# Two groups of fp32 products with the identity become TensorE transposes in a hybrid decoder trunk

## The chip, the cores and the metric

One core of one Trainium2 chip runs the whole kernel in one launch. The metric is the device time of that core in microseconds (us), as a median of several executions. The engines are TensorE (PE for its products, PEld for its weight loads), VectorE (DVE), ScalarE (ACT), GpSimd (POOL) and the DMA queues of SyncE (SP).

## What is computed

A residual stream x of 256 tokens by 1024 channels, all in float32, goes through two layers and a last norm. Each layer is a half-step feed-forward (FFN), a mixer, and another half-step FFN. The first mixer is gated DeltaNet heads beside short gated convolutions, the second is sliding-window attention.

```
def reference(x, ...):
    for li in range(2):
        x = x + 0.5 * swiglu(rmsnorm(x, ffn1_norm[li]), ...)
        h = rmsnorm(x, mix_norm[li])
        x = x + (hybrid_gdn_shortconv(h, ...) if li == 0 else sliding_window_attention(h, ...))
        x = x + 0.5 * swiglu(rmsnorm(x, ffn2_norm[li]), ...)
    return rmsnorm(x, final_norm)

def swiglu(x, w_gate, w_up, w_down):
    return (silu(x @ w_gate) * (x @ w_up)) @ w_down
```

In the DeltaNet part each head and each chunk needs the solution of a lower triangular system with a unit diagonal, `sol = triangular_solve(m, rhs)`. The kernel gets it from an inverse that it builds by doubling the size of the inverted blocks.

## The kernel before

The stages run in the order FFN 0, hybrid mixer, FFN 1, FFN 2, attention, FFN 3. Weights come as 160 chunks of 1 MB, in a ring of three buffers. For every chunk SP loads `raw` (L309), ScalarE rounds it to `w_hi` (L317), VectorE subtracts to get the remainder `w_lo` (L329, or by halves L350), and TensorE forms three products per tile: high by high (L358), high weights by low data (L359), low weights by high data (L363). All eight PSUM banks are written out by hand: GATE, UP, ACC (four banks), AUX, AUX2. Every engine's queue is a fixed program, and semaphores join them: `lo_split` tells TensorE that a chunk is split, `w_used` tells VectorE and ScalarE that its products are done.

x is held transposed, as `xT` (channels on the partitions). In FFN 0 to 2 and the mixers the output comes out transposed as well and is added to `xT` by VectorE. FFN 3 is the last one, and its down projection (`down_chunk` with `final`, L699) puts tokens on the partitions, in the four ACC banks. So the residual x has to be in these banks, with tokens on the partitions, before the first down chunk adds to it. This is the loop at L724 to L728: 16 matmuls of one 128x128 tile of `xT` each against `ident`, four tiles to a bank, where the first of a bank opens it and none closes it. On TensorE's queue it stands behind the UP chunk of group 0 and ahead of `norm_ss` (L410), which sums the squares that VectorE has added up (L508, L510, L512). VectorE takes the variance from `norm_ss` (L519, L521), ScalarE the root (L527), and then come the gate (L631), its silu (L589), the product on GpSimd (L676), `act` (L638), its high part (L599) and its remainder `act_lo` (L643), for which the first down chunk waits.

The inverse of the delta rule lives in two forms, `inv` in banks ACC 2 and 3, and its transpose `inv_t` in banks ACC 0 and 1. VectorE makes the first `inv_t` (L1102, L1104) in SBUF. The phase "start" of `hyb_tensor_phase` then brings it into PSUM: 8 matmuls (L903) of `inv_t` against the identity give `inv`, which ScalarE copies to SBUF bank by bank (L1177), and 8 matmuls (L908) of the identity against `inv_t` give `inv_t` unturned. Five levels of products then add to these banks ("left", L918, and "right", L929 and L934), spread over the projection chunks 6 to 10 of the mixer by the table `HYB_PLAN`. Each level needs a mask product of VectorE (L1106, L1117) ahead of it.

The kernel also holds real transposes, made by `nc.tensor.transpose`: of the input (L2039), of v and k in the mixer (L958, L962), and of probabilities and outputs in the attention (L1566, L1568, L1590).

Of the kernel before, what the change touches and what calls it, by code (L numbers as in the profile page):

```python
# [67 lines left out]
def trunk(nc, t, out):  # L68
# [24 lines left out]
    with ExitStack() as ctx:  # L93
# [204 lines left out]
        def number(ch):  # L298
            return ch[0] + RING * ch[1]

        def slot(ch):
            return ch[0] % RING
# [51 lines left out]
        def product(out_ap, s, wcols, mv_hi, mv_lo, start, stop=False, part=None):  # L354


            if part != 1:
                nc.tensor.matmul(out_ap, w_hi[s][:, wcols], mv_hi, start=start, stop=False, skip_group_check=True)  # L358
                i = nc.tensor.matmul(out_ap, w_hi[s][:, wcols], mv_lo, start=False, stop=False,  # L359
                                     skip_group_check=True)  # L360
            if part == 0:
                return i
            return nc.tensor.matmul(out_ap, w_lo[s][:, wcols], mv_hi, start=False, stop=stop,  # L363
                                    skip_group_check=True)
# [40 lines left out]
        def norm_ss(pe, n, columns=False):  # L405

            pe.wait_ge(sq_summed, n + 1)
            if n:
                pe.wait_ge(var_ready, n)
            last = nc.tensor.matmul(AUX[:, 0:SEQ], mean_ones[:], sq[:, 0, 0:SEQ], start=True, stop=True)  # L410
            for b in range(TB if columns else 0):
                last = nc.tensor.matmul(AUX[:, SEQ + b:SEQ + b + 1], sq[:, 0, b * P:(b + 1) * P],
                                        mean_ones[:, 0:1],
                                        start=True, stop=True)
            last.then_inc(ss_ready, 1)
# [264 lines left out]
        def ffn_tensor(pe, f, n):  # L680
            c0 = first[f"ffn{f}"]
            final = f == 3


            def down_chunk(ch, g, done=None, opens=False):
                pe.wait_ge(lo_split, number(ch) + 1)
                pe.wait_ge(act_ready, NG * f + g + 1)
                s = slot(ch)
                a_hi, a_lo = (last_hi, last_lo) if isinstance(g, int) and g == NG - 1 else (act_hi[:], act_lo[:])
                if final:  # L690

                    for b in range(TB):
                        for half in range(2):
                            for k in range(HG):
                                tok = slice(b * P, (b + 1) * P)
                                cols = slice(k * D + half * 512, k * D + (half + 1) * 512)
                                o = ACC[2 * b + half][:]
                                for st, mv in ((a_hi, w_hi), (a_lo, w_hi), (a_hi, w_lo)):
                                    last = nc.tensor.matmul(o, st[:, k, tok], mv[s][:, cols], start=False,  # L699
                                                            stop=False, skip_group_check=True)  # L700
                            if done is not None and (b, half) != (TB - 1, 1):
                                last.then_inc(done, 1)
                else:
                    for dt in range(KT):
                        for k in range(HG):
                            last = product(ACC[dt // 2][:, (dt % 2) * SEQ:(dt % 2 + 1) * SEQ], s,
                                           slice(k * D + dt * P, k * D + (dt + 1) * P),
                                           a_hi[:, k, :], a_lo[:, k, :], start=(opens and dt % 2 + k == 0))
                        if done is not None and dt % 2 and dt < KT - 1:
                            last.then_inc(done, 1)  # L710
                last.then_inc(w_used, 1)

            column_chunk(pe, (c0, 0), GATE, h_hi, h_lo, (h_ready, PAIRS * n))
            if f == 0:

                pe.wait_ge(vec_loaded, 16 * 6)
                nc.tensor.transpose(AUX2[:, 0:NVEC], vec_rows[:], ident[0:NVEC, 0:NVEC]).then_inc(vec_turned, 1)

            column_chunk(pe, (c0 + 1, 0), UP, h_hi, h_lo, early=(lo_half_split, n + 1))
            if f == 0:  # L720
                pe.wait_ge(vec_ready, 2)

            if final:
                for b in range(TB):  # L724
                    for kt in range(KT):
                        nc.tensor.matmul(ACC[2 * b + kt // 4][:, (kt % 4) * P:(kt % 4 + 1) * P],
                                         xT[:, kt, b * P:(b + 1) * P], ident, start=(kt % 4 == 0), stop=False,
                                         skip_group_check=True)  # L728

            def group(i):  # L730
                pe.wait_ge(gate_read, i + (NG * f + 1))
                column_chunk(pe, (c0 + 2, i), GATE, h_hi, h_lo)
                pe.wait_ge(up_read, i + (NG * f + 1))
                column_chunk(pe, (c0 + 3, i), UP, h_hi, h_lo)
                down_chunk((c0 + 4, i), i)

            norm_ss(pe, n)
            column_chunk(pe, (c0 + 2, 0), AUX2, h_hi, h_lo, early=(first_lo_half, 2) if f == 0 else None)
            pe.wait_ge(var_step, n + 1)
            column_chunk(pe, (c0 + 3, 0), AUX, h_hi, h_lo)  # L740
            down_chunk((c0 + 4, 0), 0, opens=not final)
            with pe.Fori(1, NG - 1) as i:
                group(i)
            down_chunk((c0 + FFN_CHUNKS - 1, 0), NG - 1, done=fin_acc if final else acc_done)
# [27 lines left out]
        def one(ap, b, h):  # L772
            n = b * HEADS + h
            return ap[:, n * P:(n + 1) * P]

        def head(ap, h):
            return ap[:, h * P:(h + 1) * P]
# [76 lines left out]
        def hyb_tensor_phase(pe, name):  # L854
# [41 lines left out]
            if name == "start":  # L896

                pe.wait_ge(inverse_t_ready, 1)
                pe.wait_ge(gates_raised, 1)
                pe.wait_ge(rows_exp, 1)  # L900
                for b in range(TB):
                    for h in range(HEADS):
                        i = mm(head(ACC[2 + b], h), one(inv_t, b, h), ident, start=(h == 0), stop=False,  # L903
                               skip_group_check=True)
                    i.then_inc(inverse_added, 1)
                for b in range(TB):
                    for h in range(HEADS):
                        mm(head(ACC[b], h), ident, one(inv_t, b, h), start=(h == 0), stop=False,  # L908
                           skip_group_check=True)
# [11 lines left out]
            if name[:5] == "right":  # L921

                n = int(name[5:])
                for b in range(TB):
# [3 lines left out]
                    for h in range(HEADS):  # L928
                        i = mm(head(ACC[2 + b], h), one(inv_t, b, h), one(prod, b, h), start=False, stop=False,  # L929
                               skip_group_check=True)  # L930
                    i.then_inc(inverse_added, 1)
                for b in range(TB):
                    for h in range(HEADS):
                        i = mm(head(ACC[b], h), one(prod, b, h), one(inv_t, b, h), start=False, stop=False,  # L934
                               skip_group_check=True)
# [24 lines left out]
            if name == "k_turn":  # L960
# [6 lines left out]
                for b in range(TB):  # L967
                    for h in range(HEADS):
                        n = b * HEADS + h
                        mm(AUX2[:, n:n + 1], tokens(kq_sq, b, h), o_par[:, 1:2], start=(n == 0), stop=False,  # L970
                           skip_group_check=True)
# [28 lines left out]
            if name == "solve1":  # L1000

                pe.wait_ge(qg_ready, 1)
                for h in range(HEADS):
                    mm(head(ACC[3], h), head(state, h), head(qg_t, h), start=(h == 0), stop=False,
                       skip_group_check=True)
# [4 lines left out]
            if name == "out1":  # L1010
                pe.wait_ge(y_copied, 2)
                for h in range(HEADS):
                    i = mm(head(ACC[3], h), one(y_tok, 1, h), one(attn, 1, h), start=False, stop=True,
                           skip_group_check=True)
                i.then_inc(o_ready, 1)
            if name[:5] == "o_sum":
# [5 lines left out]
                for h in range(HEADS):  # L1022
                    n = b * HEADS + h
                    i = mm(AUX2[:, n:n + 1], sq[:, 2 + b, h * P:(h + 1) * P], o_par[:, 0:1], start=False, stop=True,
                           skip_group_check=True)
# [192 lines left out]
        def hyb_tensor(pe, n):  # L1218
            c = first["hyb_in"]
            pe.wait_ge(rest_loaded, 16 * 5)  # L1220
            for m in range(HYB_IN):
                if m >= 4:
                    pe.wait_ge(hyb_evacuated, m - 3 if m < 6 else m - 1)
                halfway = HYB_PLAN.get((m, 0), [])

                def between():
                    if m == 1:
                        norm_ss(pe, n)
                    for x in halfway:
                        hyb_tensor_phase(pe, x)  # L1230

                column_chunk(pe, (c + m, 0), hyb_bank(m), h_hi, h_lo,
                             (h_ready, PAIRS * n) if m == 0 else None, between if m else None,
                             (lo_half_split, n + 1) if m == 1 else None)
                for x in HYB_PLAN.get((m, 1), []):
                    hyb_tensor_phase(pe, x)
# [783 lines left out]
        def _(pe):  # L2020
# [20 lines left out]
            for n, (kind, f) in enumerate(stages):  # L2041
                if n == 0:
                    pe.wait_ge(vec_ready, 1)
                    pe.wait_ge(set_up, 3)
                if kind == "ffn":
                    ffn_tensor(pe, f, n)
                elif kind == "hyb":
                    hyb_tensor(pe, n)
                else:
                    swa_tensor(pe, n)  # L2050
# [26 lines left out]
```

## Time and profile before

| | us |
|---|---|
| median of 3 runs | 1016.62 |
| lowest and highest of them | 1014.83, 1018.36 |
| the profiled execution | 1014.88 |
| its span in the trace | 1013.1 |

Outside the span lie 1.8 us of the profiled execution. TensorE is busy for 98% of the span, VectorE for 61%, ScalarE for 47%, GpSimd for 7%. The stages by the trace: the hybrid mixer from about 196 to 360 us, the attention from about 726 to 813 us, FFN 3 from there to the end.

### The profile page before, as it was taken

How to read it: one execution, taken by the hardware profiler on the slowest of the kernel's cores; microseconds unless marked ns; L12 is line 12 of the kernel's file. 1: busy time of each engine (PE TensorE's matmuls, PEld its weight loads, DVE VectorE, ACT ScalarE, POOL GpSimd, SP SyncE). 2: the span in 40 equal slices, each digit the busy share in tenths (PEclk: the TensorE clock that was granted, in tenths of full speed). 3: DMA queues.
4: the chain of work that ended last, by engine and by line, in shares of the span. 5: the costliest groups of instructions: out<-in, count | busy, mean ns of one | idle time of the engine just before them, and what ended most of it. 6: DMA issues, size and time to landing. Idle time of an engine off the chain costs nothing.

```text
span 1013.1 us, 19786 instructions
## 1 busy us (share of the span) xinstructions
PE 996.4 (98%) x8318; PEld 976.6 (96%) x8318; DVE 621.3 (61%) x649; ACT 476.7 (47%) x525; POOL 70.3 (7%) x63
## 2 busy tenths in 40 slices
PE   9999999999999999999999999999999999999997
PEld 8999999989999999999999999999998999999996
DVE  6655555789754386555548655555789476545553
ACT  7544343654543265343446543443647274443442
POOL 0101010100000001010010101010100001010100
PEclk9999999999999999999999999999999999999999
DMA  8765656543332156656555655657451255555651
GB/s 288 251 207 167 206 180 196 165 152 100 123 124 66 63 183 196 203 190 191 198 198 163 220 186 189 205 167 234 157 180 43 84 167 179 196 198 181 200 186 42
DMA packets 136307, 172.80 MB, mean 171 GB/s; under 512 B 4309, under 2 KB 123850, under 8 KB 136266
## 3 DMA queue, kind: packets, MB, share of 16 engines
q1 hardware_dynamic: 135792, 171.63, 51.9%
q8 instruction: 31, 0.51, 0.2%
q10 hardware_dynamic: 474, 0.58, 0.2%
q14 instruction: 10, 0.08, 0.0%
HBM read 171.15 MB, written 1.05 MB: 170 GB/s over the span
## 4 chain that ended last, share of the span: by engine, by line
PE 91%; DVE 5%; ACT 2%; issue 1%; DMA 0%; DVEq 0%; POOLq 0%; POOL 0%; SPq 0%; ACTq 0%
PE bank L358 25%; PE bank L359 25%; PE bank L363 25%; PE bank L699 6%; PE bank L1490 2%; DVE w_lo L329 1%; ACT w_hi L317 1%; PE bank L934 1%; PE bank L918 1%; PE bank L929 1%; DVE work L1333 1%; DMA work<-in_x 0%; PE bank L1550 0%; PE bank L1581 0%; PE bank L1580 0%
## 5 line engine op out<-in xcount | busy, mean ns | idle before, releaser
L329 DVE TENSOR_TENSOR w_lo<-raw,w_hi 128x2048 fp32r<-128x2048 f32 x152 | 349.8, 2301 | 187.7 <-ACT w_hi L317 187.7
L358 PE MATMUL bank<-h_hi_rest,w_hi 128*128 128x256 f32 x1428 | 394.1, 278 | 0.4 <-DVE h_lo_rest L479 0.4
L359 PE MATMUL bank<-h_lo_rest,w_hi 128*128 128x256 f32 x1428 | 392.8, 277 | 0.0
L363 PE MATMUL bank<-h_hi_rest,w_lo 128*128 128x256 f32 x1428 | 385.2, 277 | 0.0
L317 ACT ACTIVATE w_hi<-raw 128x2048 fp32r<-128x2048 f32 x159 | 303.0, 1910 | 150.0 <-PE bank L363 139.6
L358 PEld LDWEIGHTS bank<-h_hi_rest,w_hi 128*128 128x128 f32 x1428 | 268.3, 188 | 1.2 <-DVE h_lo_rest L479 1.0
L359 PEld LDWEIGHTS bank<-h_lo_rest,w_hi 128*128 128x128 f32 x1428 | 268.2, 188 | 0.0
L363 PEld LDWEIGHTS bank<-h_hi_rest,w_lo 128*128 128x128 f32 x1428 | 264.0, 188 | 0.0
L358 PE MATMUL bank<-act_hi,w_hi 128*128 128x256 f32 x480 | 132.6, 276 | 0.0
L359 PE MATMUL bank<-act_lo,w_hi 128*128 128x256 f32 x480 | 132.6, 276 | 0.0
L363 PE MATMUL bank<-act_hi,w_lo 128*128 128x256 f32 x480 | 132.6, 276 | 0.0
L676 POOL TENSOR_TENSOR silu_r<-silu,work 128x512 f32<-128x512 f32 x44 | 60.2, 1369 | 774.3 <-ACT silu L589 774.3
L589 ACT ACTIVATE silu<-gate 128x512 f32<-128x512 f32 x44 | 27.9, 634 | 145.6 <-DVE gate L631 145.6
L358 PEld LDWEIGHTS bank<-act_hi,w_hi 128*128 128x128 f32 x480 | 90.2, 188 | 0.1
L359 PEld LDWEIGHTS bank<-act_lo,w_hi 128*128 128x128 f32 x480 | 90.1, 188 | 0.0
L363 PEld LDWEIGHTS bank<-act_hi,w_lo 128*128 128x128 f32 x480 | 90.1, 188 | 0.0
L599 ACT ACTIVATE act_hi<-act 128x512 fp32r<-128x512 f32 x40 | 25.4, 634 | 131.7 <-PE bank L363 86.2
L643 DVE TENSOR_TENSOR act_lo<-act,act_hi 128x512 fp32r<-128x512 f32 x40 | 27.7, 692 | 62.7 <-ACT act_hi L599 62.7
L358 PE MATMUL bank<-h_hi_first,w_hi 128*128 128x256 f32 x204 | 60.4, 297 | 4.3 <-DVE w_lo L350 2.2
L363 PE MATMUL bank<-h_hi_first,w_lo 128*128 128x256 f32 x204 | 56.9, 279 | 0.0
L359 PE MATMUL bank<-h_lo_first,w_hi 128*128 128x256 f32 x204 | 56.1, 276 | 0.0
L358 PE MATMUL bank<-m_hi,w_hi 128*128 128x256 f32 (+1 forms) x200 | 55.8, 286 | 0.0
(284 smaller groups left out, 1264.8 us busy)
## 6 DMA issues: line engine op xcount, KB each, us to landing
raw<-in_ffn_w_up SPq DMA_DIRECT2D x44, 1024.0 KB, 5.3
raw<-in_ffn_w_down SPq DMA_DIRECT2D x44, 1024.0 KB, 4.9
raw<-in_ffn_w_gate SPq DMA_DIRECT2D x43, 1024.0 KB, 5.4
raw<-in_hyb_w_in SPq DMA_DIRECT2D x14, 1024.0 KB, 5.4
raw<-in_swa_w_qkv SPq DMA_DIRECT2D x6, 1024.0 KB, 5.2
raw<-in_hyb_w_out SPq DMA_DIRECT2D x4, 1024.0 KB, 5.1
raw<-in_swa_w_o SPq DMA_DIRECT2D x4, 1024.0 KB, 5.2
raw<-in_ffn_w_gate SPq DMA_DIRECT2D x2, 512.0 KB, 6.9
```

The costliest lines, as they stand in the source:

```text
L317: nc.scalar.activation(w_hi[slot(ch)][:], raw[:, slot(ch), :], ACT.Copy).then_inc(hi_split, 1)
L329: nc.vector.tensor_tensor(w_lo[slot(ch)][:], raw[:, slot(ch), :], w_hi[slot(ch)][:].bitcast(F32), ALU.subtract).then_inc(lo_split, 1)
L358: nc.tensor.matmul(out_ap, w_hi[s][:, wcols], mv_hi, start=start, stop=False, skip_group_check=True)
L359: i = nc.tensor.matmul(out_ap, w_hi[s][:, wcols], mv_lo, start=False, stop=False, skip_group_check=True)
L363: return nc.tensor.matmul(out_ap, w_lo[s][:, wcols], mv_hi, start=False, stop=stop, skip_group_check=True)
L589: nc.scalar.activation(silu[:], gate[:], ACT.Silu).then_inc(silu_ready, 1)
L599: nc.scalar.activation(hi.rearrange("p a b -> p (a b)"), act[:], ACT.Copy) \
L643: nc.vector.tensor_tensor(lo.rearrange("p a b -> p (a b)"), act[:], hi.rearrange("p a b -> p (a b)").bitcast(F32), ALU.subtract).then_inc( ...
L676: nc.gpsimd.tensor_tensor(silu_r[:].rearrange("p (a s) -> p a s", a=2), silu[:].rearrange("p (a s) -> p a s", a=2), over_rows(rstd_half[:] ...
L699: last = nc.tensor.matmul(o, st[:, k, tok], mv[s][:, cols], start=False, stop=False, skip_group_check=True)
L918: i = mm(head((AUX, AUX2)[b], h), one(step_m[n % 2], b, h), one(inv, b, h), start=True, stop=True)
L1490: i = mm(bk[:, b * CW:(b + 1) * CW], st[kt][:, b * P:(b + 1) * P], mv[s][:, kt * CW:(kt + 1) * CW], start=(start and n_pass == 0), stop=(s ...
```

## The change

Both groups of matmuls get the flag `is_transpose=True`. Their operands, their order, the banks they write, the start and stop flags and all semaphores stay as they are, and no engine has an instruction more or less in its program, nor one in another place. The 8 matmuls at L908, which turn nothing, stay products.

```diff
                     for kt in range(KT):
                         nc.tensor.matmul(ACC[2 * b + kt // 4][:, (kt % 4) * P:(kt % 4 + 1) * P],
                                          xT[:, kt, b * P:(b + 1) * P], ident, start=(kt % 4 == 0), stop=False,
-                                         skip_group_check=True)
+                                         is_transpose=True, skip_group_check=True)
...
                     for h in range(HEADS):
                         i = mm(head(ACC[2 + b], h), one(inv_t, b, h), ident, start=(h == 0), stop=False,
-                               skip_group_check=True)
+                               is_transpose=True, skip_group_check=True)
                     i.then_inc(inverse_added, 1)
```

## Rows read from the trace of the kernel before

**Rows 1.** The page: span, busy time of each engine, granted TensorE clock by slices.

```profile
span 1013.1 us, 19786 instructions
...
PE 996.4 (98%) x8318; PEld 976.6 (96%) x8318; DVE 621.3 (61%) x649; ACT 476.7 (47%) x525; POOL 70.3 (7%) x63
...
PEclk9999999999999999999999999999999999999999
```

**Rows 2.** The page: the chain that ended last, share of the span by engine.

```profile
PE 91%; DVE 5%; ACT 2%; issue 1%; DMA 0%; DVEq 0%; POOLq 0%; POOL 0%; SPq 0%; ACTq 0%
```

**Rows 3.** Waits of TensorE: who waited for whom, us in total, times, longest.

```profile
PE bank L358 <- DVE w_lo L350: 2.2, 2, 1.1
...
PE bank L1550 <- DVE work L1776: 1.6, 1, 1.6
...
PE bank L903 <- DVE work L1104: 0.8, 1, 0.8
```

**Rows 4.** The chain in order of time: start us, us, what; products and down chunk.

```profile
240.66 2.05 PE bank L903 x16
242.71 1.79 PE bank L908 x16
...
833.04 3.57 PE bank L726 x32
...
848.19 5.49 PE bank L699 x24
```

**Rows 5.** The chain in order of time: three runs of transposes in existing code.

```profile
302.72 1.02 PE bank L958 x8
...
790.19 0.88 PE bank L1566 x8
791.07 0.44 PE bank L1568 x4
```

**Rows 6.** TensorE groups by form: xcount, busy us, mean ns, idle before.

```profile
L1566 PE MATMUL bank<-kon,work 128*128 128x128 f32 x32 | 4.2, 276 | 0.3 <-DVE work L1755 0.3
...
L726 PE MATMUL bank<-kon,xT 128*128 128x128 f32 x32 | 3.7, 275 | 0.0
```

**Rows 7.** Timeline, TensorE, 789.8 to 795 us: from transposes to fp32 products.

```profile
792.88 0.60 PE L1590 MATMUL bank<-kon,work 128*128 128x128 f32 x4
793.41 0.43 PE L1579 MATMUL bank<-work 128*128 128x64 f32 x2
```

**Rows 8.** Timeline, 818 to 860 us: the norm of FFN 3 around L726.

```profile
832.46 0.42 DVE L512 TENSOR_TENSOR sq<-sq 128x256 f32<-128x256 f32 x1
...
832.80 2.28 DVE L329 TENSOR_TENSOR w_lo<-raw,w_hi 128x2048 fp32r<-128x2048 f32 x1
...
833.32 1.92 ACT L317 ACTIVATE w_hi<-raw 128x2048 fp32r<-128x2048 f32 x1 [3.74 <-DMA raw<-in_ffn_w_down]
...
836.45 0.60 PE L410 MATMUL bank<-sq,mean_ones 128*128 128x256 f32 x2
...
837.08 0.42 DVE L519 TENSOR_SCALAR var<-bank 128x256 f32<-128x256 f32 x1 [2.00 <-PE bank L410]
...
845.52 0.69 DVE L643 TENSOR_TENSOR act_lo<-act,act_hi 128x512 fp32r<-128x512 f32 x1 [0.70 <-ACT act_hi L599]
```

**Rows 9.** Timeline, 239 to 275 us: the first inverse and the second level.

```profile
239.38 1.23 DVE L1104 TENSOR_TENSOR work<-kon,work 128x1024 f32<-128x1024 f32 x1
...
251.39 1.22 DVE L1117 TENSOR_TENSOR work<-work,kon 128x1024 f32<-128x1024 f32 x1
...
257.97 1.95 PE L918 MATMUL bank<-work 128*128 128x128 f32 x16
```

**Rows 10.** Windows: stretch, its us, busy us and count by engine, PEclk, DMA.

```profile
790.10:791.50 1.40, 1.40 (x14) 1.27 (x13) 1.40 (x2) 0.00 (x0) 0.00 (x0) 1.00 0.00 0
...
1011.00:1013.00 2.00, 0.00 (x0) 0.00 (x0) 0.00 (x0) 0.00 (x0) 0.00 (x0) 0.50 0.61 233
```

**Rows 11.** The chain in order of time: the input's transposes at the start.

```profile
5.96 2.13 PE bank L2039 x8
```

## The prediction

> **What bounds the kernel now.** I read the page first. TensorE is busy for 996.4 of 1013.1 us, and its granted clock stands in the highest tenth in all 40 slices [rows 1]. The chain of work that ended last is TensorE for 91% [rows 2]; the rest is a few hand-overs through VectorE and ScalarE at the seams between stages. The waits of TensorE say the same from the other side: its 12 groups of waits add up to about 11 us, the longest being the first split halves at two stage starts, a wait in the attention for a copy of VectorE, and 0.8 us ahead of L903, where TensorE waits for the first inverse [rows 3]. So time taken off TensorE's queue is time taken off the kernel, unless one of these waits stands right behind it and grows. Both edited places lie on the chain: L903 with L908 behind it, and L726 [rows 4].
>
> **What a product with the identity costs.** The program has 16 matmuls at L726 and the trace has 32 records of them [rows 6]: each fp32 product runs as two passes. The 32 take 3.57 us in the chain [rows 4], which is 0.112 a pass and 0.223 a product. L908, the same kind of product, gives 1.79 us for 8, or 0.224 [rows 4]. The mean of 275 ns in the groups is the length of one record, and the next one starts well before it ends, so I don't multiply by it; the pace in the chain is the price.
>
> **What a transpose costs.** The attention has fp32 transposes of the same shape, with the identity as the second operand. There L1566 is 32 matmuls in the program and 32 records in the trace [rows 6], one pass each. Eight take 0.88 us and the next four 0.44 [rows 5]: 0.110 each. The eight of L958 in the mixer take 1.02, or 0.128 each, with the change to the products behind them in it [rows 5]. I take 0.110 for one in a run, and price the change separately. Four transposes that start at 792.88 would by that pace be done at 793.32, and the fp32 product behind them starts at 793.41 [rows 7]: 0.09 us for the change to a product. In today's program there is no such gap behind L726, since L410 is of the same kind. I charge 0.08 at each of the two places.
>
> **The residual in FFN 3.** 16 x (0.223 - 0.110) = 1.81, less 0.08 = 1.73 us off TensorE's queue. What could take it back is behind it. Next on the queue is L410, which needs the sum of squares. VectorE finishes that at 832.46 + 0.42 = 832.88 [rows 8], just when L726 begins, so it is long there when L410 comes 1.73 us early, at about 834.7. L410 takes 0.60, and its result is there at about 835.3. VectorE is then at the split of a chunk until 832.80 + 2.28 = 835.08 [rows 8]. It is free 0.2 us before the result, so the variance (L519, now at 837.08) moves up by the whole 1.73. This is the tightest place of the change. ScalarE, which takes the root later, is done with its split at 833.32 + 1.92 = 835.24 [rows 8], more than two us before it is asked. From the variance on, the chain root, gate, silu, GpSimd, `act`, `act_lo` runs on work that TensorE doesn't feed; it now ends at 845.52 + 0.69 = 846.21 [rows 8], and the first down chunk begins at 848.19 [rows 4]. The cover is 2.0 us, and both ends move up together. If the variance could not move at all, 2.0 us would still cover the 1.73. So the term holds from either end of this doubt: 1.73 us. All loads behind it are released by splits, which follow TensorE in turn.
>
> **The first inverse in the mixer.** 8 x (0.223 - 0.110) = 0.90, less 0.08 = 0.82 us. Before L903 TensorE waits for VectorE's L1104 (239.38 + 1.23 = 240.61) [rows 3, 9], and no edit moves that; the gain lies after the wait. Behind it stand L908, which needs nothing new, and projection chunk 6. VectorE works without a pause there, so its queue does not move up while TensorE does, and the question is who needs it next. The second level's mask (L1117) is ready at 251.39 + 1.22 = 252.61, and the products that need it start at 257.97 [rows 9]: 5.4 us of room for a shift of 0.82. ScalarE's copies of `inv` follow TensorE and come earlier. From there to the end of the mixer no wait of TensorE is in the trace. The waits that do come later (stage starts and attention) are at the ends of chains that begin with TensorE's own last products, so they move along and don't grow. The term is 0.82 us.
>
> **The sum.** 1.73 + 0.82 = 2.55 us, or 0.25%. From both sides: if a transpose with accumulation flags ran at L958's 0.128, the sum would be 24 x 0.095 = 2.3; if the change between kinds cost nothing, 2.7. Against the profiled execution it gives 1014.88 - 2.55 = 1012.3. That execution was 1.7 us below the median of the runs, so for a median I take 1016.62 - 2.55 = 1014.1, and say 1014.0.
>
> The Trainium skill, TensorE: Matmul & The Clock Gate, section Terms, says of the transpose mode that it is four times faster for FP32. By that rule a transpose would take a quarter of 0.223, an estimate of 0.056 us, and the sum would be 24 x 0.167 = 4.0 us. The measured ratio is 2.0 (0.223 to 0.110), so the trace does not agree, and I go by the trace.
>
> **The rivals.** *Faster transposes than the rows show.* In the trace every pass of a 128-row weight load comes at 0.11 us whatever streams behind it. If the transpose were bound by something that is absent in the two new places, each could take half of that, 0.055: 24 x 0.168 = 4.0 us, 1012.6 by the median. Against it: the runs of L958, L1566 and L1590 lie in three surroundings and keep the pace.
>
> *The flag does nothing here.* The old transposes come out of another call, without the open accumulation group. If the flag on these left two passes, the time would stay at 1016.6. A weaker form is that one of the two gains is swallowed: 1015.8 without the residual's part, if VectorE's split ran late and the down chunk had no cover, 1014.9 without the inverse's.
>
> *Slower: the clock falls behind the transposes.* At the start of the kernel the transposes of the input take 2.13 us for 8 [rows 11], 0.266 each, 2.4 times the later pace, and TensorE stays slow to at least 8.1 us. If TensorE fell to the lower of its two clock levels (0.50 of 2.4 GHz, which the trace shows only at the idle end [rows 10]) behind each run of transposes, for the 8 us that the start shows at least, it would lose 4 us at each place: 8 - 2.55 = 5.5 us slower, 1022.1 by the median. It decides from 5.1 us at half clock in all, since such a stretch loses half its length. Against it: a stretch with 12 transposes in a row has a granted clock of 1.00 [rows 10], and TensorE is full before and behind both new runs.
>
> The Trainium skill, same page, Part 4 on the PE-mode transpose, states that the full clock does not engage for the transpose mode, which is the rule that speaks against this change. The granted clock of 1.00 over twelve transposes says it does not bite on runs as short as these.
>
> **How the numbers follow.** The forecast (both terms, 2.3 to 2.7 us) gets 0.86, the faster transpose 0.03, no effect or half of it 0.08, the clock 0.03. About 0.3% (3 us) is what a measurement of this kernel can tell from no change. The forecast's 0.25% lies just inside that bound, and the runs before spread over 3.5 us, so the medians can put it on either side: of its 0.86 I give 0.35 to faster, 0.50 to the same and 0.01 to slower. With the rivals, faster is 0.35 + 0.03 = 0.38, same 0.50 + 0.08 = 0.58, slower 0.01 + 0.03 = 0.04. For the range I take the forecast of 1014.0 with the spread of such medians, about 2.3 us to each side, and let the upper end reach to the case of no effect; the faster transpose and the half effects lie inside: 1011.7 to 1016.6.
>
> **What would show it right or wrong.** In the changed kernel's profile L726 must have 16 records and take about 1.8 us, L903 8 records and 0.9. L410 must start 1.7 us earlier behind the start of L726, and L519 with it: if L519 is later than 0.2 us behind L410's end, the split of VectorE was in its way. TensorE's waits must be the same groups with the same lengths. The distance from L903's start to L726's start must be 0.8 us shorter, and from L726's start to the end 1.7. The granted clock must stay at 1.00 behind both places. I am wrong if a transpose takes other than 0.11 us, or if a wait of TensorE has grown by what the pass count gave.

## The result and the profile after

The changed kernel takes 1011.71 us (11 runs, 1011.37 to 1013.33) beside 1015.06 us for the kernel before (11 runs, 1014.62 to 1018.36): a ratio of 0.9966 with a 95% interval of 0.9956 to 0.9975. That is 3.35 us, or 0.34%, faster, with 0.25% to 0.44% in the interval. The forecast was 2.55 us (0.25%) and 1014.0 us, with more chance on "within 0.3%" than on "faster".

The page of the changed kernel:

```profile
span 1009.7 us, 19738 instructions
...
PE 992.4 (98%) x8294; PEld 972.7 (96%) x8294; DVE 621.7 (62%) x649; ACT 476.0 (47%) x525; POOL 70.5 (7%) x63
...
PE 91%; DVE 5%; ACT 2%; issue 1%; DMA 0%; DVEq 0%; POOLq 0%; POOL 0%; SPq 0%; ACTq 0%
```

TensorE has 8294 records in place of 8318 [rows 1]: the 24 passes are gone, and with the 24 weight loads they make the 48 instructions that the span lost. The shares of the chain are those of [rows 2]. The kernel is bound as it was.

The chain in order of time, of the changed kernel (start us, us, what):

```profile
240.51 1.09 PE bank L903 x8
241.60 1.79 PE bank L908 x16
246.14 1.78 PE bank L918 x16
...
831.66 1.75 PE bank L726 x16
833.41 0.43 PE bank L410 x2
844.81 5.49 PE bank L699 x24
```

The same view of the kernel before, two rows that [rows 4] left out:

```profile
247.25 1.78 PE bank L918 x16
...
836.61 0.43 PE bank L410 x2
```

From these rows and [rows 4] the gain comes apart. L903 to L918 took 247.25 - 240.66 = 6.59 us and now takes 246.14 - 240.51 = 5.63: 0.96 off. L726 went from 3.57 to 1.75: 1.82 off. L410 to L699 went from 848.19 - 836.61 = 11.58 to 844.81 - 833.41 = 11.40: 0.18 off, in a stretch that the change doesn't touch. Together 2.96. The spans differ by 3.4; the other 0.4 us is 0.15 ahead of L903, which is the start of the kernel, and 0.3 between L918 and L726 less what the rounding takes. Those 0.3 are scatter: L918 to L726 is 585.79 us in the first trace of the kernel before, 585.48 in a second one (`e8_before`, below), and 585.52 and 585.48 in two of the changed kernel. Most of them lie in the products between 806 and 820 us, whose pace differs between the two traces of the kernel before (shown further down).

Two of the distances that the prediction asked for came out longer than it said: L903's start to L726's start is 1.23 us shorter (0.8 were forecast; 0.96 are the transposes and 0.27 this scatter), and L726's start to the end is 2.0 us shorter (1.7 were forecast).

The tight place, in the timeline of the changed kernel:

```profile
831.42 2.28 DVE L329 TENSOR_TENSOR w_lo<-raw,w_hi 128x2048 fp32r<-128x2048 f32 x1
...
833.25 0.60 PE L410 MATMUL bank<-sq,mean_ones 128*128 128x256 f32 x2
...
833.88 0.42 DVE L519 TENSOR_SCALAR var<-bank 128x256 f32<-128x256 f32 x1 [0.18 <-PE bank L410]
...
842.32 0.69 DVE L643 TENSOR_TENSOR act_lo<-act,act_hi 128x512 fp32r<-128x512 f32 x1 [0.70 <-ACT act_hi L599]
```

VectorE's split ends at 833.70, L410 at 833.85, and L519 starts at 833.88 with 0.18 us of idle time ahead of it, put down to L410. So VectorE was free just in time, as in the forecast, and `act_lo` (843.01) keeps 1.8 us ahead of the down chunk.

The waits of TensorE after:

```profile
PE bank L358 <- DVE w_lo L350: 2.3, 2, 1.1
...
PE bank L903 <- DVE work L1104: 0.8, 1, 0.8
```

These two are those of [rows 3] to 0.1 us, and all twelve groups are still there. Four of the others differ by 0.2 to 0.3 us from the first trace of the kernel before, two of them (L1566 and L358 behind `h_lo_rest`) by as much as its second trace does (0.6 us each in both). No wait took the place of what was removed.

### The profile page after: what moved, and what is told of

Read it like the earlier page. It is cut to its first block, busy times and chain, and to the rows that moved or that the text cites. A ratio compares the mean times of both kernels' runs of the same rounds, so it can differ in the third digit from the quotient of the medians.

```text
span 1009.7 us, 19738 instructions
## 1 busy us (share of the span) xinstructions
PE 992.4 (98%) x8294; PEld 972.7 (96%) x8294; DVE 621.7 (62%) x649; ACT 476.0 (47%) x525; POOL 70.5 (7%) x63
## 4 chain that ended last, share of the span: by engine, by line
PE 91%; DVE 5%; ACT 2%; issue 1%; DMA 0%; DVEq 0%; POOLq 0%; POOL 0%; SPq 0%; ACTq 0%
PE bank L358 25%; PE bank L359 25%; PE bank L363 25%; PE bank L699 6%; PE bank L1490 2%; DVE w_lo L329 1%; ACT w_hi L317 1%; PE bank L934 1%; PE bank L929 1%; PE bank L918 1%; DVE work L1333 1%; DMA work<-in_x 0%; PE bank L1550 0%; DVE work L1761 0%; ACT work L1675 0%
## 5 line engine op out<-in xcount | busy, mean ns | idle before, releaser
L358 PE MATMUL bank<-h_hi_rest,w_hi 128*128 128x256 f32 x1428 | 393.9, 278 | 0.6 <-DVE h_lo_rest L479 0.6
L358 PEld LDWEIGHTS bank<-h_hi_rest,w_hi 128*128 128x128 f32 x1428 | 268.2, 188 | 1.4 <-DVE h_lo_rest L479 1.2
L358 PE MATMUL bank<-act_hi,w_hi 128*128 128x256 f32 x480 | 132.6, 276 | 0.0
L589 ACT ACTIVATE silu<-gate 128x512 f32<-128x512 f32 x44 | 27.8, 632 | 145.5 <-DVE gate L631 145.5
L358 PEld LDWEIGHTS bank<-act_hi,w_hi 128*128 128x128 f32 x480 | 90.1, 188 | 0.0
L358 PE MATMUL bank<-h_hi_first,w_hi 128*128 128x256 f32 x204 | 60.6, 298 | 4.4 <-DVE w_lo L350 2.3
L358 PE MATMUL bank<-m_hi,w_hi 128*128 128x256 f32 (+1 forms) x200 | 55.5, 285 | 0.0
```

The source lines that it names most:

```text
L589: nc.scalar.activation(silu[:], gate[:], ACT.Silu).then_inc(silu_ready, 1)
```

## Experiments

Three readings are compared. A: only the passes count, with no charge for going from a transpose to a product. B: what follows the transposes also gets faster. C: the prediction's sum.

### One half at a time, and both again

`e1_ffn` has only the first hunk of the diff, `e2_inv` only the second, `e3_both` is the changed kernel.

> Only the residual of FFN 3 is transposed, the first inverse stays a product. Theory A (passes alone, no charge for the change of kind): L726 takes 1.75 us in place of 3.57, 1.8 us faster than before. Theory B (the products behind the transposes also run faster, as they did by 0.18 us in the changed kernel): 2.0 us or more faster, with L410 to L699 taking 11.4 us and not 11.6. Theory C (the prediction, with a charge of 0.08 for the change of kind): 1.73 us.

> Only the first inverse is transposed, FFN 3 keeps its products. Theory A: 0.96 us faster than before, all of it between the starts of L903 and L918. Theory B: more than 1.1 us, with a shift that goes on growing behind L918. Theory C: 0.82 us.

> The changed kernel once more, beside its two halves on one chip. If the halves add up: the sum of e1_ffn and e2_inv, 2.8 us by theory A, 2.55 by C. By theory B 3.3 us again. In its trace the stretches of products at 0.118 us a piece between 806 and 820 us, and their absence behind L410, come back only if they belong to the change (B); by A they lie elsewhere than in the first trace of the changed kernel.

All were compared with 26 runs of the kernel before, of median 1014.95.

| kernel | median us | lowest | ratio, 95% interval | L903 to L918, less | L726 | L410 to L699 |
|---|---|---|---|---|---|---|
| before | 1014.95 | 1014.33 | | | 3.57 | 11.58 |
| e1_ffn | 1012.82 | 1012.35 | 0.9979, 0.9970 to 0.9988 | 0 | 1.75 | 11.40 |
| e2_inv | 1015.06 | 1013.55 | 0.9997, 0.9988 to 1.0006 | 0.87 | 3.57 | 11.58 |
| e3_both | 1011.73 | 1011.52 | 0.9970, 0.9959 to 0.9981 | 0.96 | 1.75 | 11.40 |

The residual alone is worth 2.1 us by the medians and 2.0 by its trace (1.82 + 0.18). The inverse alone is not to be seen in its median: the interval reaches from 1.2 us faster to 0.6 slower. Its trace shows the pass count all the same:

```profile
240.88 1.09 PE bank L903 x8
241.98 1.79 PE bank L908 x16
246.60 1.78 PE bank L918 x16
```

Taken by the lowest runs, the halves are 2.0 and 0.8 and both together 2.8. The halves add up. A holds for the passes. B holds for 0.18 us behind L726; behind L903 nothing got faster. L410 to L699 is 11.40 with the transposes in both traces of the changed kernel and in `e1_ffn`. The 0.87 of `e2_inv` is the same 0.96 at L903, less 0.08 us that the products of projection chunk 6 behind L908 took longer (4.62 us from L908 to L918, and 4.54 in `e3_both`), at the same code.

### The price of a transpose and the clock behind many

The loop over the residual is written 16 times in a row into the same banks, on transposes and on products.

```diff
-                for b in range(TB):
+                for b in [b for _ in range(16) for b in range(TB)]:
                     for kt in range(KT):
```

> The changed kernel with the group of 16 transposes in FFN 3 written 16 times in a row into the same banks, 256 transposes. Passes alone: 15 x 1.76 = 26.4 us more than the changed kernel, granted clock 1.00 throughout. If transposes let the clock fall: after some of them the granted clock stands at 0.50, each then takes 0.2 us or more, and the products behind them start slowly too; up to 50 us more.

> The kernel before with its 16 products in FFN 3 written 16 times in a row, 256 products, 512 passes. Passes alone: 15 x 3.57 = 53.6 us more than before, so that a product costs 0.223 and, with the run of 256 transposes beside it, the ratio of the two is 2.03. By a ratio of four the transposes would take 13 us.

The chain of `e5_turns_x16`:

```profile
833.48 27.95 PE bank L726 x256
861.42 0.43 PE bank L410 x2
```

The chain of `e6_products_x16`:

```profile
832.77 57.17 PE bank L726 x512
889.94 0.43 PE bank L410 x2
```

A transpose is 27.95 / 256 = 0.109 us and a product 57.17 / 256 = 0.223, a ratio of 2.05. The factor of four that the Trainium skill states (TensorE: Matmul & The Clock Gate, section Terms) does not show here: each pass has its own weight load of 128 rows, and the pace is one such load and pass in 0.11 us for both kinds. One execution of each took 1039.50 and 1068.02 us. The first is 27.8 us above the changed kernel and not 26.4, since in that execution the clock fell once in the mixer, 520 us earlier, as told below.

The windows of `e5_turns_x16` (stretch, its us, busy us and count of PE, PEld, DVE, ACT, POOL, granted clock, DMA):

```profile
833.00:845.00 12.00, 12.00 (x113) 12.00 (x112) 2.52 (x2) 1.95 (x1) 0.00 (x0) 1.00 0.54 180
845.00:861.00 16.00, 16.00 (x149) 16.00 (x148) 0.00 (x0) 0.00 (x0) 0.00 (x0) 1.00 0.00 1
```

The granted clock stays at 1.00, the 2.4 GHz level, through 28 us in which TensorE does nothing but transposes. The rule of the Trainium skill, same page, Part 4, that the full clock does not engage for the transpose mode, is not what these fp32 transposes do: a clock that is already at the full level was kept. Whether a low clock would rise behind transposes alone, no run here shows. The slower rival falls for the two new places.

### How much VectorE would let through

`e7_four_turns` keeps 4 of the 16 transposes, one to a bank, so that three quarters of the residual are missing from the output.

```diff
-                    for kt in range(KT):
+                    for kt in (0, 4):
```

> The changed kernel with only 4 of the 16 transposes in FFN 3, one to a bank; the other three quarters of the residual are left out of the output. TensorE comes to L410 1.3 us earlier still, while VectorE is at its split for longer than that. The prediction's reading: the variance moves up by only 0.15 us, act_lo ends at about 842.9 by the clock of the changed kernel's trace, TensorE reaches the down chunk at 843.5, so nothing is lost and the kernel is 1.3 us faster than the changed one (about 4.2 faster than before). Rival: the late variance holds the down chunk, the gain is 0.3 us or less and a wait of TensorE stands at L699.

Its timeline:

```profile
831.62 2.28 DVE L329 TENSOR_TENSOR w_lo<-raw,w_hi 128x2048 fp32r<-128x2048 f32 x1
...
832.14 0.60 PE L410 MATMUL bank<-sq,mean_ones 128*128 128x256 f32 x2
...
833.83 0.42 DVE L519 TENSOR_SCALAR var<-bank 128x256 f32<-128x256 f32 x1
...
842.25 0.69 DVE L643 TENSOR_TENSOR act_lo<-act,act_hi 128x512 fp32r<-128x512 f32 x1 [0.70 <-ACT act_hi L599]
...
843.55 0.39 PE L699 MATMUL bank<-w_hi,act_hi 128*128 128x512 f32 x1
```

L410 ends at 832.74, and the variance starts only at 833.83, when VectorE is done with its split. The variance is held for 1.1 us, and it costs nothing: `act_lo` ends at 842.94, 0.6 us before the down chunk. L410 to L699 is 11.41, as behind all 16 transposes, and L726 is 0.44 us. The median is 1011.03 (4 runs), only 0.7 us under that of the changed kernel, where 1.3 were expected; the lowest is 1010.19, 1.2 us under the lowest of the changed kernel, and the spans differ by 1.1 (1008.6 and 1009.7). The forecast's reading of the cover holds. From the 0.6 us that are left I estimate the next limit, which no run tried: beyond about 0.6 us more, VectorE's split order would decide.

### What makes the 0.18 us behind L726

`e8_before` is the kernel before again. `e9_turns_x2` writes the 16 transposes twice, so that they take the time of the 16 products.

> The kernel before, unchanged, for a second trace. If the stretches of products at 0.118 us (806 to 820 us and 837 to 843 us in its first trace) are scatter, they lie elsewhere now and its span differs from 1013.1 by a few tenths; if they belong to the kernel, they come back in the same places.

> The changed kernel with the 16 transposes of FFN 3 written twice, so that TensorE spends there the time of the 16 products of before (3.5 us). The way from L410 to L699 took 11.58 us behind the products of before and 11.40 behind the transposes. If the kind of instruction makes the 0.18, it is 11.40 here; if the length of the stretch (and so what the products behind it meet) makes it, 11.58. In time: 1.75 us more than the changed kernel by the first, 1.93 by the second.

`e8_before` took 1015.03 us, with a span of 1013.2, and has 11.58 from L410 to L699 once more. `e9_turns_x2` takes 1013.98 us (10 runs, ratio 0.9986, 0.9977 to 0.9996). That is 2.3 us above the changed kernel by the medians, 2.0 by the lowest runs, where 1.75 or 1.93 were expected; with this scatter the times don't choose between the two readings, and the chain has to:

```profile
833.86 3.49 PE bank L726 x32
837.35 0.43 PE bank L410 x2
848.75 3.43 PE bank L699 x15
```

848.75 - 837.35 = 11.40. So the length of the stretch doesn't make the difference.

The stretch from 806 to 820 us answered otherwise. The kernel before in its first trace, and in `e8_before` (stretch, its us, busy us and count by engine, granted clock, DMA):

```profile
806.00:820.00 14.00, 14.00 (x122) 14.00 (x121) 8.83 (x13) 8.30 (x12) 0.00 (x0) 1.00 0.20 63
```

```profile
806.00:820.00 14.00, 14.00 (x126) 14.00 (x125) 9.00 (x14) 8.28 (x12) 0.00 (x0) 1.00 0.21 68
```

The slow stretch of the first trace, 0.118 us from one product to the next, ran at 0.113 in the second, with the same kernel and the same clock. `e4_turn_back` and `e11_turn_back_2` (below), also one kernel, differ there in the same way. So a difference of this size can be scatter between executions. Behind L410 it was not: the 0.118 us came back in each of the three traces with 16 products there, and in none of the others.

The windows of 6 us behind L410, of the kernel before:

```profile
837.00:843.00 6.00, 6.00 (x53) 6.00 (x52) 5.27 (x5) 2.43 (x4) 1.13 (x1) 1.00 0.47 162
```

and of the changed kernel:

```profile
834.00:840.00 6.00, 6.00 (x55) 6.00 (x54) 5.15 (x5) 2.43 (x4) 1.33 (x1) 1.00 0.58 184
```

Two more products fit in the same time at the same granted clock of 1.00, though the DMA engines are busier. Taken 12 starts at a time: behind the 16 products of before (three traces, `e2_inv` among them) the distance is 0.118 us for the second to the fourth dozen and 0.113 to 0.115 later, behind transposes 0.113 to 0.115 from the second dozen on. But behind the 256 products of `e6_products_x16` it is 0.113 to 0.115 as well, and the whole is 11.41. The kind of instruction alone doesn't settle it either. The gain of 0.18 is shown; its cause stays open.

### A version without L908, and the clock in the mixer

`e4_turn_back` takes the 8 products at L908 away and gets the transposed inverse as 8 transposes of the copied inverse, behind the first products of level 1.

```diff
                     i.then_inc(inverse_added, 1)
-                for b in range(TB):
-                    for h in range(HEADS):
-                        mm(head(ACC[b], h), ident, one(inv_t, b, h), start=(h == 0), stop=False,
-                           skip_group_check=True)
...
                     i.then_inc(left_done, 1)
+                for b in range(TB if n == 1 else 0):
+                    for h in range(HEADS):
+                        mm(head(ACC[b], h), one(inv, b, h), ident, start=(h == 0), stop=False,
+                           is_transpose=True, skip_group_check=True)
```

> On top of the change the 8 products at L908 go too: the transposed inverse comes into its banks as 8 transposes of the copied inverse, placed behind the first products of level 1. Theory A (passes saved alone): 0.9 us faster than the changed kernel, 3.7 faster than before, since level 1 already waits for the copies. Rival: the copies of ScalarE are now too late, since L908 was what hid them; they take 0.6 us each and projection chunk 6 hides them as well, so I expect no new wait.

The runs: 1010.41, 1010.73, 1012.40, 1012.73, 1012.88 and 1012.94 us, median 1012.57, ratio to before 0.9969 (0.9957 to 0.9981). The lowest is where the pass count puts it, 1.0 us under the changed kernel's lowest, and no new wait of TensorE stands in the trace, but four of six lie 2 us higher. The profiled execution is one of them (1012.40), and its windows say why:

```profile
304.00:308.00 4.00, 4.00 (x43) 3.81 (x42) 2.51 (x4) 2.56 (x3) 0.00 (x0) 1.00 0.00 0
308.00:311.50 3.50, 3.50 (x19) 3.50 (x18) 1.67 (x1) 0.00 (x0) 0.00 (x0) 0.51 0.18 38
```

From 308 us on the granted clock is at its lower level, 1.2 GHz, for 3.4 us, and TensorE gets 19 products done. `e11_turn_back_2`, the same kernel in another execution, has 33 there at the full clock:

```profile
308.00:311.50 3.50, 3.50 (x33) 3.50 (x33) 1.74 (x1) 0.00 (x0) 0.00 (x0) 1.00 0.17 35
```

What the fall costs stands in the chain of `e4_turn_back`:

```profile
306.14 1.68 PE bank L970 x16
...
312.29 1.78 PE bank L977 x16
```

and of `e11_turn_back_2`:

```profile
306.20 1.68 PE bank L970 x16
...
310.75 1.78 PE bank L977 x16
```

That is 6.15 us in place of 4.55, or 1.6 us.

What TensorE did before it fell, in the timeline of `e4_turn_back`:

```profile
304.81 0.74 PE L951 MATMUL bank<-work,sq 64*64 64x64 f32 x10
305.49 0.66 PE L962 MATMUL bank<-kon,work 128*128 128x128 f32 x4
305.98 1.84 PE L970 MATMUL bank<-o_par,sq 128*128 128x1 f32 x16
```

It ran products of 64 by 64, four old transposes and 16 passes of one column, without idle time. `e11_turn_back_2` ran the same instructions and kept its clock, so they alone don't decide it. The new transposes lie over 60 us earlier or 500 later; `e5_turns_x16` and `e9_turns_x2` show the fall behind the same products, from 308.2 and from 309.8 us on. Whether the kernel before has it too is open: both its traces are free of it, but its runs spread as far, and nearly all those above 1015.8 us have the lower mean clocks (the granted clock, averaged over the span). Such falls would also explain the spread of the changed kernel, though both its traces are free of them: of its 11 runs the three with a mean clock of 0.995 to 0.997 are the three at 1013.2 to 1013.3, and the eight with 0.998 or 0.999 lie between 1011.4 and 1012.2.

A low mean clock doesn't tell where the clock fell. In `e1_ffn` (0.997, 1012.73 us) it fell at the start of the kernel, from 8.3 to 11.7 us, within the transposes of the input and the first products behind them:

```profile
8.00:11.00 3.00, 2.50 (x13) 2.13 (x11) 2.49 (x5) 2.86 (x7) 0.00 (x0) 0.51 1.10 346
```

There TensorE also waits for transfers and for ScalarE, and that execution lies 0.1 us under the median of its kernel.

So I moved the one-column products (L970) into the middle of projection chunk 12, behind the products of the phase "attention".

```diff
             if name == "k_turn":
...
-                pe.wait_ge(set_up, 7)
-                pe.wait_ge(kq_squared, 4)
-                for b in range(TB):
-                    for h in range(HEADS):
-                        n = b * HEADS + h
-                        mm(AUX2[:, n:n + 1], tokens(kq_sq, b, h), o_par[:, 1:2], start=(n == 0), stop=False,
-                           skip_group_check=True)
             if name == "attention":
...
                 i.then_inc(pair_products, 1)
+                pe.wait_ge(set_up, 7)
+                pe.wait_ge(kq_squared, 4)
+                for b in range(TB):
+                    for h in range(HEADS):
+                        n = b * HEADS + h
+                        mm(AUX2[:, n:n + 1], tokens(kq_sq, b, h), o_par[:, 1:2], start=(n == 0), stop=False,
+                           skip_group_check=True)
```

> On top of e4_turn_back the 8 one-column products at L970 move from behind the small products and transposes ahead of projection chunk 12 into the middle of that chunk. If that dense stretch of small work is what lets the clock fall in some executions (0.50 for 3.4 us at 308 us in the trace of e4_turn_back), no execution has a mean clock of 0.997 or less any more, and the median falls to the low group of e4_turn_back, about 1010.6 us. If the fall has another cause, a third or more of the executions stay 1.7 us longer.

> e4_turn_back once more, beside e10_moved_sums: low group at 1010.5 us, high group 1.7 to 2.3 us above it; how many fall into each decides the median. Passes alone give 3.9 us under before within the low groups (2.96 and 0.9).

> e10_moved_sums once more, for more executions. Of the kernel without the move (e4_turn_back, e11_turn_back_2) 5 of 11 executions lay 1.7 us or more above the lowest, of e10_moved_sums none of 5. If the move keeps the clock up, again none is more than 0.8 us above the lowest and none has a mean clock of 0.997 or less, with a median of 1010.8. If the 5 were luck, two or so of these lie at 1012.4 or above.

| kernel | runs | median us | lowest, highest | ratio to before, 95% interval |
|---|---|---|---|---|
| e4_turn_back | 6 | 1012.57 | 1010.41, 1012.94 | 0.9969, 0.9957 to 0.9981 |
| e11_turn_back_2 | 5 | 1011.05 | 1010.60, 1013.05 | 0.9962, 0.9949 to 0.9976 |
| e10_moved_sums | 5 | 1010.82 | 1010.66, 1011.00 | 0.9957, 0.9943 to 0.9970 |
| e12_moved_sums_2 | 5 | 1011.10 | 1010.59, 1011.31 | 0.9959, 0.9945 to 0.9972 |

Without the move 5 of 11 runs lie 1.7 us or more above the lowest, with it none of 10, and none of these has a mean clock under 0.998. That is what the move was to do, and over all 21 runs luck would give it about once in forty-five times. But the runs come from three chips, and four of the five late runs from one, on which the moved version never ran. On the chip that had both, it is one late run of 5 without the move against none of 5 with it, which shows nothing; 9 of the 30 runs there of all kernels without the move (this one, `e9_turns_x2`, the kernel before) lie 1.5 us or more above the lowest of their kernel, and at that rate 5 runs without one come once in six times. On the chip of `e12_moved_sums_2` none of the 9 runs of the kernel before was late either (1014.74 to 1015.78 us). So that the move keeps the clock up is not shown; the other reading, that the fall depends on the chip or on chance, stands beside it. This version is faster than the kernel before, by 4.2 to 4.4 us against the runs beside it. It lies 0.6 to 0.9 us under the changed kernel's median, which was not run beside it.

## Why the prediction was right and where it was wrong

The prediction had the mechanism right, half the passes at two places on the chain. What failed are sizes: the charge for going from a transpose to a product, which isn't there, and the 0.18 us behind L726, which it put at nothing. So its sum was 2.55 us where the traces show 2.96, and on this sum it gave more chance to "within 0.3%" than to "faster".

**What bounds the kernel: right.** Time taken off TensorE's queue at L903 and L726 went through to the end. The chain's shares and the waits stayed.

**The price of a pass: right.** 0.223 us for a product and 0.110 for a transpose were forecast; the long runs measure 0.223 and 0.109.

**The charge for going from a transpose to a product: wrong.** It was 0.08 us at each place, read from [rows 7], where the start after L1590 came 0.09 late. L726 took 1.75 us for 16 with L410 at once behind it, which is 16 times 0.109 with nothing added, and the term was 1.82 and not 1.73. The inverse measured 0.96 and not 0.82: 0.08 of the difference is the charge, and the rest lies in L903 itself, whose products took 2.05 us in [rows 4] and not 8 x 0.223. The gap in [rows 7] had another cause, which the weight loads of the same timeline name, in the kernel before:

```profile
793.41 0.30 PEld L1579 LDWEIGHTS bank<-work 128*128 128x128 f32 x2 [0.17 <-DVE work L1776]
```

The weight load waited for a copy by VectorE, and the product with it. I had read the row of PE and not that of PEld. L958's 0.128 was misread in the same way: of its eight transposes the second starts 0.165 us behind the first and the others follow at 0.109, so what is above the pace lies at the front of the run and not in the change to the products behind it.

**No effect on what follows: wrong by 0.18.** The products behind L410 ran closer to each other. Why is open. The sum of the terms should have been 2.96 and was 2.55.

**The cover: right.** VectorE came free 0.15 us before L410's result; `e7_four_turns` shows that even a late variance is hidden.

**The base and the bound: wrong, and the largest part of the miss in the time itself.** The profiled execution gave 1014.88 - 2.55 = 1012.3, and the prediction then moved up to the median of three runs, 1016.62. Eleven runs have a median of 1015.06, and the three held two of the highest. Of the 2.3 us between 1014.0 and 1011.71, 1.56 come from there, 0.41 from the mis-sized terms, and the rest from scatter. The measured time lies within the range by a hundredth, at its lower end, which is luck. And the chance for "within 0.3%" rested on a forecast of 0.25%: the 0.41 us that the terms missed and about 0.4 us of scatter carried it over the bound. The bound was too coarse as well. The prediction had it from no row, and the interval of the measured ratio reaches 0.1% to each side, so that a gain of 2.55 us would have been clear of no change too.

**The rivals.** The factor of four is refuted by the long runs, and so is a clock that falls behind the new transposes. The flag does what it says: 32 records became 16, 16 became 8. The clock does fall in this kernel, but elsewhere, and for a reason that stays open.

## What to carry to other kernels

An fp32 matmul against the identity that only turns a tile costs two passes where a transpose costs one, also when the bank stays open for later products to add to: 0.11 us less for a 128x128 tile, and worth all of it where TensorE's queue is the chain. Price such an edit from the pace in a run of its kind, not from a single gap, since a gap behind a few instructions may be a wait. And before you add a small effect to a median of three runs, look whether the profiled execution and the lowest runs agree with it: here a clock drop of 3.4 us in some executions cost 1.6 us, half of what the whole edit gave.

## What was not expected of the hardware

In a kernel that keeps TensorE busy for 98% of the time, the granted clock fell to 0.50 for 3.4 us in some executions, behind 64x64 products, four transposes and one-column products with no idle time among them, while another execution of the same kernel kept it at 1.00 behind the same instructions. It cost 1.6 us (19 records from 308 to 311.5 us in place of 33). With the one-column products moved, none of 10 runs was late, but few runs and different chips leave open whether the move did it. 256 transposes in a row, 28 us, did not lower the clock. And products of one and the same form ran at 0.118 us apart in some stretches and at 0.113 to 0.115 in others with the granted clock at 1.00 in both. From 806 to 820 us this differed between executions of one kernel. Behind L410 it did not: it was 0.118 in all three traces in which 16 fp32 products stand ahead, and in none behind transposes or behind 256 such products.
